# The value products of two attention groups, turned round: V stationary in two column halves

## The edit

The value products are turned round. V (128 keys x 64 columns) is now the stationary operand and the turned weights move, 128 columns. The product of the differential head goes to PSUM partitions 0 to 63, that of the latent head to partitions 64 to 127, in the other of two banks, and the two are issued alternately for each block of keys. So the two units of a pair now have the same tile, and `pv` takes a pair at a time. The result has V's columns on the partitions; after each pair of heads ScalarE copies it to SBUF (`copy_o`), TensorE turns it back with eight 128x128 transposes (`turn_o`), and VectorE scales it from there (`o_out`). Turned chunks have six places instead of four, the maps are numbered one by one with three pairs for differential units and two single ones for latent units, and a few small steps and one load move to later places.

```diff
-DIFF_TILES = [7, 0, 6, 1, 5, 2, 4, 3]
-MLA_TILES = [0, 7, 1, 6, 2, 5, 3, 4]
-UNITS = [unit for p in range(DH) for d, m in zip(DIFF_TILES, MLA_TILES) for unit in ((0, p, d), (1, p, m))]
+TILES = [7, 0, 6, 1, 5, 2, 4, 3]
+UNITS = [(kind, p, i) for p in range(DH) for i in TILES for kind in range(2)]
...
+def number_turns():
+
+    order, after = [], []
+    for u in range(NU):
+        if u > PAIR and u % PAIR == 3:
+            order += [("o", 2 * (u // PAIR) - 2 + half) for half in range(2)]
+        order += [("p", CHUNKS_BEFORE[u] + k) for k in range(len(chunks_of(u)))]
+        after.append(len(order))
+    order += [("o", 2 * DH - 2 + half) for half in range(2)]
+    return order, {k: n for n, k in enumerate(order)}, after
...
+def paired(r):
+
+    u, c = CHUNKS[r]
+    return PAIRED_BEFORE[u // 2] + c + 1
+
+
+def map_at(u, m):
+
+    return 6 + u // 2 % 2 if UNITS[u][0] else 2 * (u // 2 % 3) + m
...
                     for c, (lo, hi) in enumerate(chunks_of(u)):
                         r = CHUNKS_BEFORE[u] + c
-                        act.wait_ge(pe_t, r + 1)
-                        if r >= 4:
-                            act.wait_ge(pe_v, r - 3)
+                        act.wait_ge(pe_t, TURN["p", r] + 1)
+                        if r >= NPT:
+                            act.wait_ge(pe_v, paired(r - NPT))
                         n = (hi - lo) * P
-                        A(PT[r % 4][:, 0:n], bank(4 + r % 2, 0, n), ACT.Copy).then_inc(a_pt, 1)
+                        A(PT[r % NPT][:, 0:n], bank(4 + TURN["p", r] % 2, 0, n), ACT.Copy).then_inc(a_pt, 1)
+
+                def copy_o(p):
+
+                    act.wait_ge(pe_v, PAIRED_BEFORE[T * (p + 1)])
+                    if p >= 1:
+                        act.wait_ge(pe_t, TURN["o", 2 * p - 1] + 1)
+                    A(oT, PS[:, 6 * 512:8 * 512], ACT.Copy).then_inc(a_oc, 1)
...
                         dve.wait_ge(pe_s, s + 1)
-                        if u >= NPM:
-                            dve.wait_ge(pe_t, CHUNKS_BEFORE[u - AHEAD])
-                        V.tensor_tensor_reduce(Pm[u % NPM][m][:, 0:nk], PS[:, (s % 2) * 1024:(s % 2) * 1024 + nk],
+                        if u >= 6 - 2 * kind:
+                            dve.wait_ge(pe_t, TURNED[u - 6 + 2 * kind])
+                        V.tensor_tensor_reduce(Pm[k][:, 0:nk], PS[:, (s % 2) * 1024:(s % 2) * 1024 + nk],
...
                 def o_out(h):
 
-                    p, kind = h // 2, h % 2
-                    dve.wait_ge(pe_v, CHUNKS_BEFORE[PAIR * (p + 1) - 1 + kind])
-                    o = 64 * (p + DH * kind)
-                    chain[0] += 1
-                    V.memset(tmp1, 0.0).then_inc(dv_ch, 1)
-                    dve.wait_ge(dv_ch, chain[0])
-                    V.tensor_tensor(O[:, :, o:o + 64], bank(6 + kind).rearrange("p (t d) -> p t d", t=T),
-                                    spread(rinv[:, 2 * kind + p % 2, :, 0], 2, [P, T, 64]), ALU.mult).then_inc(dv_o, 1)
+                    p, half = h // 2, h % 2
+                    n = TURN["o", h]
+                    dve.wait_ge(pe_t, n + 1)
+                    if half == 0:
+                        chain[0] += 1
+                        V.memset(tmp1, 0.0).then_inc(dv_ch, 1)
+                        dve.wait_ge(dv_ch, chain[0])
+                    for kind in range(2):
+                        o, lo = 64 * (p + DH * kind), 4 * (half ^ kind)
+                        ins = V.tensor_tensor(O[:, lo:lo + 4, o:o + 64],
+                                              bank(4 + n % 2).rearrange("p (t d) -> p t d", t=4)[:, :, 64 * kind:64 * kind + 64],
+                                              spread(rinv[:, 2 * kind + p % 2, lo:lo + 4, 0], 2, [P, 4, 64]), ALU.mult)
+                    ins.then_inc(dv_o, 1)
...
+                def turned(n):
+
+                    if n >= 2:
+                        kind, k = TURNS[n - 2]
+                        pe.wait_ge(dv_o if kind == "o" else a_pt, k + 1)
+                    return 4 + n % 2
+
                 def turn_p(u):
+
                     if UNITS[u][0]:
                         pe.wait_ge(a_exp, MAPS_BEFORE[u + 1])
                     else:
-                        pe.wait_ge(dv_comb, DIFFS_BEFORE[u + 1])
+                        pe.wait_ge(dv_comb, u // 2 + 1)
                     for c, (lo, hi) in enumerate(chunks_of(u)):
-                        r = CHUNKS_BEFORE[u] + c
-                        if r >= 2:
-                            pe.wait_ge(a_pt, r - 1)
+                        b = turned(TURN["p", CHUNKS_BEFORE[u] + c])
                         for k in range(lo, hi):
-                            ins = TR(bank(4 + r % 2, (k - lo) * P, (k - lo) * P + P),
-                                     Pm[u % NPM][0][:, k * P:k * P + P], ident)
+                            ins = TR(bank(b, (k - lo) * P, (k - lo) * P + P), Pm[map_at(u, 0)][:, k * P:k * P + P],
+                                     ident)
                         ins.then_inc(pe_t, 1)
 
-                def pv(u):
-                    kind, n, i = UNITS[u]
-                    if u % PAIR < 2 and n >= 1:
-                        pe.wait_ge(dv_o, 2 * n - 1 + kind)
-                    for c, (lo, hi) in enumerate(chunks_of(u)):
-                        r = CHUNKS_BEFORE[u] + c
-                        pe.wait_ge(a_pt, r + 1)
+                def turn_o(p):
+
+                    for half in range(2):
+                        b = turned(TURN["o", 2 * p + half])
+                        for k in range(4):
+                            o = (4 * half + k) * P
+                            ins = TR(bank(b, k * P, k * P + P), oT[:, o:o + P], ident)
+                        ins.then_inc(pe_t, 1)
+
+                def pv(v):
+                    p, i = UNITS[2 * v][1], UNITS[2 * v][2]
+                    if i == TILES[0] and p >= 1:
+                        pe.wait_ge(a_oc, p)
+                    for c, (lo, hi) in enumerate(chunks_of(2 * v)):
+                        r, s = CHUNKS_BEFORE[2 * v] + c, CHUNKS_BEFORE[2 * v + 1] + c
+                        pe.wait_ge(a_pt, s + 1)
+                        o = (i % 4) * P
                         for k in range(lo, hi):
-                            v = Vm[:, k, n, :] if kind else Vd[:, k, n * DVD:(n + 1) * DVD]
-                            ins = MM(bank(6 + kind, 64 * i, 64 * i + 64), PT[r % 4][:, (k - lo) * P:(k - lo) * P + P],
-                                     v, start=(k == 0), stop=(k == i))
+                            q = (k - lo) * P
+                            MM(bank(6 + i // 4, o, o + P, parts=64), Vd[:, k, p * DVD:(p + 1) * DVD],
+                               PT[r % NPT][:, q:q + P], start=(k == 0), stop=(k == i))
+                            ins = MM(PS[64:128, (7 - i // 4) * 512 + o:(7 - i // 4) * 512 + o + P], Vm[:, k, p, :],
+                                     PT[s % NPT][:, q:q + P], start=(k == 0), stop=(k == i))
                         ins.then_inc(pe_v, 1)
 
                 for u in range(AHEAD):
@@ -2020,11 +2084,14 @@
                 for u in range(NU):
                     if u + AHEAD < NU:
                         scores(u + AHEAD)
-                    if u >= 2:
-                        pv(u - 2)
+                    if u > PAIR and u % PAIR == 3:
+                        turn_o(u // PAIR - 1)
+                    if u % 2 and u >= 3:
+                        pv(u // 2 - 1)
                     turn_p(u)
-                pv(NU - 2)
-                pv(NU - 1)
+                pv(NV - 1)
+                pe.wait_ge(a_oc, DH)
+                turn_o(DH - 1)
```

More of the change, by code:

```diff
@@ L100 @@
 NYG = 4
-NPM = AHEAD + 1
+NV = NU // 2
 MAPS_BEFORE = [sum(maps_of(v) for v in range(u)) for u in range(NU + 1)]
-DIFFS_BEFORE = [sum(1 - UNITS[v][0] for v in range(u)) for u in range(NU + 1)]
-CHUNKS_BEFORE = [sum(len(chunks_of(v)) for v in range(u)) for u in range(NU + 1)]
+CHUNKS_BEFORE = [sum(len(chunks_of(w)) for w in range(u)) for u in range(NU + 1)]
+PAIRED_BEFORE = [CHUNKS_BEFORE[2 * v] // 2 for v in range(NV + 1)]
+NPT = 6
+def number_turns():
[7 more added lines that the diff above has]
+    return order, {k: n for n, k in enumerate(order)}, after
+TURNS, TURN, TURNED = number_turns()
+CHUNKS = [(u, c) for u in range(NU) for c in range(len(chunks_of(u)))]
+def paired(r):
[3 more added lines that the diff above has]
+    return 6 + u // 2 % 2 if UNITS[u][0] else 2 * (u // 2 % 3) + m
 def number_projections():
@@ L331, in build @@
         assert top[0] == TABS
-        g2row = at(top[0], D)
+        g2row, oT = at(top[0], D), at(top[0], 2 * 512)
         tabq, tabk = new(T, 2, MR), new(T, 2, MR)
@@ L341, in build @@
         pm_at = [RE + 4 * KB * k for k in range(5)] + [60 * KB, 56 * KB, WUQ]
-        Pm = [[at(pm_at[2 * k + m], SEQ) for m in range(2)] for k in range(NPM)]
+        Pm = [at(pm_at[k], SEQ) for k in range(8)]
         wr = new(KC, G + E)
@@ L353, in build @@
         krs = new(T)
-        mxs, sums, rat, rinv = new(2 * NPM), new(2 * NPM), new(NPM), new(4, T, 2)
```

(53 more changed lines are left out.)

## The computation

```python
# differential head, queries q0:q1, keys 0:kv_end
s = jnp.einsum('bqhmd,bkhmd->bmhqk', q[:, q0:q1], k[:, :kv_end]).astype(f32) * scale + bias
p = jax.nn.softmax(s, axis=-1)
p_diff = p[:, 0] - lam * p[:, 1]
o = jnp.einsum('bhqk,bkhd->bqhd', p_diff.astype(v.dtype), v[:, :kv_end])
# latent head
s = jnp.einsum('bqhd,bkhd->bhqk', q[:, q0:q1], k[:, :kv_end]).astype(jnp.float32) * scale
p = jax.nn.softmax(jnp.where(allowed, s, -jnp.inf), axis=-1)
o = jnp.einsum('bhqk,bkhd->bqhd', p.astype(v.dtype), v[:, :kv_end])
```

## The kernel as it stood

| | before |
|---|---|
| median of 3 runs | 2065.49 us |
| the profiled execution's own time | 2063.19 us |
| its span in the trace | 2061.2 us |
| PE busy | 1929.4 us (94%) |
| PEld busy | 1494.0 us (72%) |
| DVE busy | 1327.1 us (64%) |
| ACT busy | 1087.0 us (53%) |
| chain that ended last, PE's share | 81% |
| of it `pv`, line 2014 | 7% |
| of it `scores`, line 1988 | 7% |
| of it `turn_p`, line 2001 | 4% |

### Its profile

How to read it: one execution, slowest core, us unless ns; L and a number is a source line. 1 busy time by engine, 2 the same in 40 slices (tenths; PEclk the granted TensorE clock), 3 DMA queues, 4 the chain that set the end, 5 groups by cost and what they waited for, 6 DMA issues and landing times.

```text
span 2061.2 us, 29357 instructions
## 1 busy us (share of the span) xinstructions
PE 1929.4 (94%) x9958; PEld 1494.0 (72%) x9958; DVE 1327.1 (64%) x2591; ACT 1087.0 (53%) x2014; POOL 346.9 (17%) x318
## 2 busy tenths in 40 slices
PE   7999899999999999999489998899999999999991
PEld 4689658888787777776247896588888877777770
DVE  2556568888555866666345566688885658666664
ACT  3335368788211666666233443687881126666650
POOL 1000230000001233332120002200000012333330
PEclk9999999999999999999789999999999999999996
DMA  6023201213125999998740232021132269999968
GB/s 258 31 92 127 62 1 32 62 32 114 62 103 212 378 346 361 366 364 303 274 155 31 92 126 62 1 54 40 32 113 87 98 263 355 356 368 367 365 253 321
DMA packets 118610, 366.90 MB, mean 178 GB/s; under 512 B 19178, under 2 KB 27988, under 8 KB 118484
## 3 DMA queue, kind: packets, MB, share of 16 engines
q1 hardware_dynamic: 98900, 327.50, 44.6%
q0 software_dynamic: 18432, 33.60, 4.3%
q10 hardware_dynamic: 1152, 4.19, 0.5%
HBM read 323.28 MB, written 75.50 MB: 193 GB/s over the span
## 4 chain that ended last, share of the span: by engine, by line
PE 81%; DVE 9%; issue 3%; ACT 3%; DMA 2%; PEldq 1%; POOL 0%; SPq 0%; another core or an unknown queue 0%; ACTq 0%; POOLq 0%; DVEq 0%
PE PS L2168 16%; PE PS L1855 11%; PE PS L2189 10%; PE PS L2122 9%; PE PS L2014 7%; PE PS L1988 7%; PE PS L1823 5%; PE PS L2001 4%; PE PS L2153 3%; DVE mem L1425 1%; PE PS L1801 1%; DMA mem<-in_exp_w 1%; PE PS L2068 1%; PE PS L1944 1%; PE PS L1815 1%
## 5 line engine op out<-in xcount | busy, mean ns | idle before, releaser
L1688 DVE TENSOR_TENSOR w_up_low<-mem,w_up_high 128x2048 fp32r<-128x2048 f32 x128 | 287.6, 2288 | 195.7 <-ACT w_up_high L1053 195.6
L973 ACT ACTIVATE mem<-mem 128x1024 f32<-128x1024 f32 (+7 forms) x288 | 221.1, 770 | 79.9 <-DVE mem L1425 79.9
L1425 DVE CUSTOM_DVE_ANT_0 mem<-PS,mem 128x1024 f32<-128x1024 f32 (+7 forms) x288 | 210.5, 754 | 65.6 <-PE PS L1988 62.8
L1053 ACT ACTIVATE w_up_high<-mem 128x2048 fp32r<-128x2048 f32 x128 | 237.5, 1906 | 27.9 <-DMA mem<-in_exp_w 27.9
L2189 PE MATMUL PS<-mem 128*128 128x512 f32 x512 | 231.9, 595 | 2.5 <-ACT mem L1072 2.5
L2014 PEld LDWEIGHTS PS<-mem 128*128 128x128 f32 x1728 | 216.8, 192 | 21.9 <-issue 10.5
L2168 PE MATMUL PS<-w_up_high,rows_high 128*128 128x512 f32 x512 | 223.0, 436 | 0.7 <-DVE rows_low L1696 0.7
L670 POOL TENSOR_SCALAR mem<-mem 128x1 f32<-128x1 f32 (+3 forms) x90 | 22.2, 246 | 1163.9 <-ACT mem L918 405.0
L2014 PE MATMUL PS<-mem 128*128 128x64 f32 x1728 | 215.5, 270 | 0.0
L2168 PE MATMUL PS<-w_up_high,rows_low 128*128 128x512 f32 x512 | 200.3, 391 | 0.0
L2168 PE MATMUL PS<-w_up_low,rows_high 128*128 128x512 f32 x512 | 199.3, 389 | 0.0
(11 more groups left out here) (282 smaller groups left out, 3653.3 us busy)
## 6 DMA issues: line engine op xcount, KB each, us to landing
mem<-in_exp_w SPq DMA_DIRECT2D x192, 1024.0 KB, 14.8
mem<-y_rows SPq DMA_DIRECT2D x32, 512.0 KB, 7.6
mem<-in_w_in SPq DMA_DIRECT2D x6, 1536.0 KB, 6.8
k_stack<-qk_parts SPq DMA_DIRECT2D x36, 256.0 KB, 4.3
q_stack<-qk_parts SPq DMA_DIRECT2D x36, 256.0 KB, 6.4
out<-mem SPq DMA_DIRECT2D x2, 4096.0 KB, 15.4
mem<-in_w_out SPq DMA_DIRECT2D x16, 512.0 KB, 8.3
mem<-out SPq DMA_DIRECT2D x16, 512.0 KB, 4.2
```

The lines of the kernel that those rows point to most:

```text
L973: A(v, v, ACT.Exp, bias=mxs[:, k:k + 1], scale=-1.0, accum_out=sums[:, k:k + 1]).then_inc(a_exp, 1)
L1053: A(w_up_hi[b % 2][c].bitcast(F32R), w_up[b % 4][c], ACT.Copy).then_inc(m_wh, 1)
L1425: V.tensor_tensor_reduce(Pm[u % NPM][m][:, 0:nk], PS[:, (s % 2) * 1024:(s % 2) * 1024 + nk], (mask if kind else dist)[:, SEQ - nk:SEQ], -1 ...
L1688: V.tensor_tensor(w_up_lo[b % 4][c].bitcast(F32R), w_up[b % 4][c], w_up_hi[b % 2][c], ALU.subtract).then_inc(m_wl, 1)
```

## On the chip

Slower: a run takes 0.99% more time than it did.

| | before | changed |
|---|---|---|
| median | 2066.57 us (4 runs) | 2085.62 us (4 runs, 2084.29 to 2090.4) |
| ratio | | 1.0099, 95% interval 1.0084 to 1.0113 |
| the profiled execution's own time | 2063.19 us | 2090.4 us |
| its span in the trace | 2061.2 us | 2088.4 us |
| PE busy | 1929.4 us (94%) | 1904.0 us (91%) |

The changed kernel is slower by 19 us. Its profiled execution is the slowest of its four, so differences of spans read a little high.

The account below looks back on a forecast made before the run. TensorE was taken to bound the attention: 81 us net off it, of which waits leave about 25 gained a layer, less 2 or 3 at each layer's end, 45 in all. So 2065 to 2020 us, between 1995 and 2084.

Parts of the forecast that it names:

- The halves overlap: Value products: both column halves work at once, likelier than not; 1728 records at about 56 instead of 109 ns.
- the 128 columns of weights set the pace of a record: Value products before: a record passes every 109 ns, paced by 128 weight columns although only 64 columns move.
- What TensorE is relieved of: Value products in both layers: 91 us off TensorE with overlap, 81 us net of transposes, 40 a layer.
- the turns back: After the value products: 96 added transposes at about 109 ns, 10 us more for TensorE.
- TensorE sets the pace until VectorE is full: Attention: TensorE busy 226.3 of 230 us, VectorE 185.9; some 40 us of room a layer, about 25 gained.
- engines that wait for each other: Attention stretch: three engines can't all be full, so some 205 us where 230 were, with TensorE and VectorE at 186.
- exposed chains between long tiles: Attention: long tiles together and short ones together expose chains that nine-block neighbours covered; part of the 205 us.
- The uneven pairs: Attention's unit order, long tiles beside long ones: with the tails some 5 to 10 us in the slower case.
- The ends: End of each layer's attention, where copy, turn and scaling follow each other: 2 or 3 us lost a layer.
- The other side: Halves do not overlap: products keep 190 us, turns add 10, uneven pairs and tails 5 to 10; 2082 us; slower 0.29.

## Afterwards

### Why the prediction was wrong

The prediction was 2020 us, between 1995 and 2084; measured were 2085.62 us, and 2066.57 before. Below, a step is the work on two heads, 16 units; each layer has six.

**The main cause.** To give both column halves work at once, the change takes the products of two units together. Then TensorE has no products left to do between most of its turns, where it did them while VectorE and ScalarE finished the next weights. That grouping, put into the kernel before without the rest (equal tiles, six places for turned chunks, products by pairs, blocks still stationary), took 2138.4 us. The same kernel with equal tiles and its products unit by unit took 2072.8 us. That is 66 us (61 if the ratios to the kernel before are subtracted), or 5.2 us a step (35.73 to 40.92), both at a granted clock of 1.00. The six places are in this difference too; they were not tried alone. All else in the change, the two halves at once among it, brings the time from there to 2085.6 us, but not back to 2066: a step of the changed kernel takes 37.3 us instead of 36.2, with TensorE busy for 33.2 us of it instead of 36.1.

Two reserves. The bursts of products in the changed kernel are half as long (1.9 us for 32 records instead of 3.5), so what the grouping costs there can differ from the 61 to 66 us. And no run kept the two halves at once while spreading a pair's products over both of its turns, or split the key blocks of one unit over the halves; whether the change can win that way stays open.

**The halves overlap: right.** The prediction took it as likelier than not that both column halves work at once. They do: a pair of records starts within 0.01 us and passes every 0.11 us, where one passed before. The Trainium skill ("TensorE: Matmul & The Clock Gate", Part 3) says that matmuls in distinct column groups run concurrently, and the trace agrees, for float32 with 64 columns each. That the 128 columns of weights set the pace of a record before is not shown: with 64 columns of weights and 128 moving the pace in one half is the same 0.11 us.

**What TensorE is relieved of: right in kind, a little large.** 91 us less for products was said. By the starts of the records the products hold TensorE for 9.3 us a step instead of 15.6, 76 us less in twelve steps. Its busy time fell by only 25 us in all (1929.4 to 1904.0), in part since the turns back come on top, some 10 us; what makes the rest of the difference no run shows.

**TensorE sets the pace until VectorE is full: wrong, and this is the step that failed.** The prediction read 226 us of TensorE and 186 of VectorE in 230 us as 40 us of room a layer, and took 25 of them as gained. But the next slowest was close behind TensorE: it is the loop that scores, bias, exponential, combining, turn and copy make through three in-order queues. With a third of the products left, 10.5 us less for TensorE in every step of 36.2, the kernel before took 2070.9 us (ratio 1.0024): no gain. Its steps took 35.7 to 37.4 us, at a granted clock of 0.91 to 0.95; at full clock the estimate is 34.2 us, from the step of 35.7 at 0.95. So in that order of work some 2 us a step, 24 in all, could be had from the products, however cheap they became, and there the lower clock took even these back. The busy shares didn't show this: before, the chain lay on TensorE for 90%, which says who ended last and not how far behind the next one is.

**What the new order does to the waits: left out.** The prediction allowed for engines that wait for each other (205 us where 186 were the least) and for exposed chains between long tiles; it had no term for grouping the products, which makes TensorE itself wait before its turns. In 150 us of the attention its weight loads for turns waited 1.0 us for VectorE's combining before and 19.0 us after, and 10.7 us of waits for ScalarE's copies came on top. There, product time isn't free either: when the lower half's products of each chunk were issued before the upper half's, which made the products 2.9 us longer a step, the step became 1.85 us longer and the kernel took 2110.2 us.

**The uneven pairs cost a little: the wrong part of the change was charged.** The prediction blamed long tiles beside long ones. Equal tiles alone cost 9 us in the kernel and made a step shorter (36.2 to 35.7 us).

**The turns back: right in their length.** Eight turns a step were put at under 1 us of TensorE. Without turns and copy a step was 1.0 us shorter at the same clock. The total of that run (2087.7 us) shows no gain; its further steps had a granted clock of 0.95 and took 37.8 us.

**The ends: 2 or 3 us a layer said, 8 to 9 measured.** Of 13.0 us more in the first layer the four middle steps make 4.3. The start-up makes 5.1, for which the prediction had no term. The last step and the way to the next stage make 3.6, close to what was said: from the last product to the next stage's first turn it is 9.4 instead of 5.8 us, and a part of this is a granted clock of 0.89 instead of 1.00.

**The other side.** The prediction's way to a slower kernel gave 2082 us, close to what was measured, and that is luck: its reason was that the halves would not overlap, and they do.

### What to carry to other kernels

Before shortening the engine that is busy all the time, leave a part of its work out and time that, and read the granted clock beside the time: here a run without two thirds of the products would have shown that at most a few us a step were to be won. In a pipeline of in-order queues, work that depends on nothing recent is worth more as filler between the steps that wait than as time saved; joining it into larger blocks, even to make it twice as fast, opens waits on both sides. A busy share near 100% and a chain on one engine tell who is last and not by how much. And when an edit is meant to undo an overlap, look in its trace whether it did.

### What the runs showed of the hardware

- Two float32 matmuls of 128x64 stationary and 128 moving columns, one into PSUM partitions 0 to 63 and one into 64 to 127 of another bank, overlap fully when issued in turn: a pair of records every 0.11 us. Their weight loads, 0.14 us each in the trace, start together too.
- The overlap doesn't need strict alternation. With eight records of one half issued before eight of the other, the other half started after five, and 32 records took 2.53 us, against 1.92 when alternated and 3.52 for 32 records of the full width.
- Changing between the two shapes is not free. In the timeline of the changed kernel the turn that follows a product starts 0.20 us after it, where product follows product in 0.11 us; the weight load before it stood idle for 0.17 us (second pair of lines). In the kernel before, where products and turns both have 128 stationary columns, the turn behind a product starts 0.11 us after it (first pair: sixteen records with a last one of 0.27 us end at 378.95, and the turn starts at 378.79). The Trainium skill ("TensorEngine Tiling (Array Packing)", Key Properties) says that changing the tiling mode drains TensorE; the trace agrees. At the eight places a step where products end it is some 0.7 us together, an estimate.

```profile
377.05 1.90 PE L2014 MATMUL PS<-mem 128*128 128x64 f32 x16
378.79 0.28 PE L2001 MATMUL PS<-mem 128*128 128x128 f32 x1
390.66 0.27 PE L2078 MATMUL PS<-mem 128*64 128x128 f32 x1
390.86 0.98 PE L2053 MATMUL PS<-mem 128*128 128x128 f32 x7
```

- Less work for TensorE can come with less clock. With TensorE busy for 36.1 of 36.2 us a step the granted clock was 1.00, with 33.2 of 37.3 still 1.00; with 29.9 of 35.7 it was 0.95, with 31.0 of 36.7 it was 0.91, and with 31.8 of 38.5, in the changed kernel with a third of its products, 0.91. These are means of two levels, 1.00 and 0.50 (in the kernel before with a third of its products the stretch from 383.4 to 386.8 us stands at 0.50). The steps of that last kernel were longer than those with all the products (38.5 to 39.9 us against 37.3). The kernel without the turning back went from 36.25 to 37.82 us a step as its clock went from 1.00 to 0.95, with the same instructions.
